# Layer 1 of a hybrid decoder step: half the keys for prompt tile 0, the prompt before the samples, the short convolution and one pair's key pages on Pool

### What does this kernel compute?

```python
def prompt_dsa(q, k, v, qi, ki, wi):          # one block of 128 queries at a time
    ...
        sc = indexer_scores(qib, wib, ki)
        sc = jnp.where((key_pos[None, :] <= qpos[:, None])[None], sc, NEG)
        _, idx = lax.top_k(sc, topk)
        valid = idx <= qpos[None, :, None]
        return sparse_attend(qb, k[bi, idx], v[bi, idx], valid)
...
def sample_dsa(q, k, v, qi, ki, wi, cache_k, cache_v, cache_kidx, page_table):
    ...
    ki_past = cache_kidx[page_table].reshape(bd, past, IDX_DIM)
    ...
    _, idx = lax.top_k(sc, topk)
    ...
    k_sel = jnp.where(from_past, cache_k[page, off].astype(k.dtype), k[bi, nidx])
    v_sel = jnp.where(from_past, cache_v[page, off].astype(v.dtype), v[bi, nidx])
...
def short_conv_mixer(din, bg, cg, prev, conv_w):
    y, new_buf = causal_dw_conv(cg * din, prev, conv_w)
    return bg * y, new_buf
```

### What does the change do?

Prompt tile 0 now sees only keys 0 to 127 (`SEEN`), in the indexer's scores, the choice, the attention scores, the exponentials, the turns and the weighing, and each tile has a buffer of its own for its probabilities. TensorE does tile 0's scores behind the third channel group of the gate, tile 1's right behind it, and tile 0's turns ahead of pair 0's keys. The convolution and its gate leave VectorE for Pool, which does them after the value pages of two samples; ScalarE waits for them in `turn_prompt(0)`, and TensorE before the samples' output projection. Pair 3's key pages are issued by Pool, and SyncE issues pairs 2, 1, 0. The last replacement of the choice is left out.

```diff
-            for q in PAIRS:
+            for q in (2, 1, 0):
                 if q == 2:
                     sp.wait_ge(sem("dots_mm"), 4)
...
                 if count == 1:
+                    pool.wait_ge(sem("dots_mm"), 4)
+                    for b in (6, 7):
+                        with pool.Fori(0, NPG // 4) as j4:
+                            pool.load(ids, pages.bitcast(I32)[0:1, ds(j4 * 4 + b * NPG, 4)])
+                            for u in range(4):
+                                page = pool.snap(ids[u], min_val=0, max_val=N_POOL - 1)
+                                pool.dma_start(k_pages[b][:, ds(j4 * 4 + u, 1), :],
+                                               inp["cache_k"][0, ds(page, 1)].rearrange("a p g d -> p a (g d)")
+                                               ).then_inc(sem(KEYS3[0]), 16)
                     rsqrt(qk_rs, qk_ms, 30, 8)
             pool.wait_ge(sem("cg_mm"), CA)
             load_values(4)
             load_values(5)
+
+            pool.wait_ge(sem("cd_ready"), 2 * CA)
+            pool.wait_ge(*reached("halo1_ready"))
...
+            for j in range(3):
+                w = vecA[:, :, 34 + j:35 + j]
+                own.mark(pool.tensor_tensor(tap_p if j else out_p, cd_p[:, :, j:j + SEQ], w.to_broadcast([P, CA, SEQ]), ALU.mult))
+                own.mark(pool.tensor_tensor(tap_s if j else out_s, cd_s[:, :, :, j:j + NT], w.unsqueeze(3).to_broadcast([P, CA, NB, NT]), ALU.mult))
+                if j:
+                    own.wait()
+                    own.link(pool.tensor_tensor(mix1T[:, 4:8, :], mix1T[:, 4:8, :], conv_tap, ALU.add))
+            own.wait()
+            for c in range(CA):
+                pool.wait_ge(sem("din_ready"), CA + c + 1)
+                ins = pool.tensor_tensor(mix1T[:, 4 + c, :], mix1T[:, 4 + c, :], bg[:, c, :], ALU.mult)
+            ins.then_inc(*reaches("conv_d_ready"))
             pool.wait_ge(sem("rotT_mm"), 8)
             pool.wait_ge(sem("kv_stored"), 16 * 9)
             load_values(6)
             load_values(7)
-            pool.wait_ge(*reached("conv_d_ready"))
...
+            def turn_prompt(i):
+
+                for g in range(2 + 2 * i):
+                    act.wait_ge(sem("pt_prompt_mm"), 2 * i + g + 1)
...
+                if i == 0:
+                    act.wait_ge(*reached("conv_d_ready"))
                 act.wait_ge(sem("pv_p_mm"), i + 1)
                 copy(mix1T[:, 0:4, P * i:P * i + P], bank(6, 4, P), "att_ready")
...
+            exp_prompt(0)
             turn_keys(1)
-            exp_prompt(0)
+            share_prompt(0)
+            exp_prompt(1)
             keep_scores(2)
+            turn_prompt(0)
+            share_prompt(1)
             turn_keys(0)
-            turn_prompt(0)
-            exp_prompt(1)
             keep_scores(3)
             turn_prompt(1)
             keep_scores(1)
...
+                if c == 2:
+                    pe.wait_ge(sem("cd_ready"), 2 * CA)
+                    scores_prompt(0)
...
+            scores_prompt(1)
             turn_keys(1)
-            pe.wait_ge(sem("s_p_taken"), 1)
+            pe.wait_ge(sem("s_p_taken"), 2)
             pe.wait_ge(sem("tails1_ready"), 2)
             pe.wait_ge(*reached("q_blk_ready"))
             scores(2)
+            turn_prompt(0)
             turn_keys(0)
-            scores_prompt(1)
-            turn_prompt(0)
-            pe.wait_ge(sem("s_p_taken"), 2)
             scores(3)
             turn_prompt(1)
             scores(1)
...
-            choose_halves({8: qk_sums, 12: qk_rotate, 14: short_conv, 17: pack_queries, 19: conv_gate,
-                           21: lambda: prompt_max(0), 24: lambda: prompt_probs(0), 27: lambda: prompt_max(1), 30: lambda: prompt_probs(1)})
+            choose_halves({8: qk_sums, 12: qk_rotate, 18: gated_inputs, 20: pack_queries, 21: lambda: prompt_max(0),
+                           24: lambda: prompt_probs(0), 26: lambda: prompt_max(1), 28: lambda: prompt_probs(1)})
```

More of the change, by code:

```diff
@@ L487, in step_program @@
         bg = at(MIX1, CA, T)
-        probs_p = at(B3, 8, SEQ)
+        probs_p = [at(FREE + 6 * T, 8, P), at(B3, 8, SEQ)]
+        SEEN = (P, SEQ)
+        conv_tap = at(ZB + 3 * 1092 + 12 * P, CA, T)
         probs_pT = at(HT, 8, 2, P)
@@ L592, in step_program @@
         RSTD = [1, 5, 6, 9]
-        VALUES = [("h_stored0", 64), ("h_stored1", 64), ("p_ssm_stored", 16), ("tails_stored", 192)]
+        KEYS3 = ("h_stored0", 64 + 2 * 16 * NPG)
+        VALUES = [KEYS3, ("h_stored1", 64), ("p_ssm_stored", 16), ("tails_stored", 192)]
         def hT3(i, g):
@@ L625, in step_program @@
                        "x_lo_ready", "tok_cleared", "ki_centred", "wsT_ready", "q_packed", "sc_p_taken", "work_s_ready",
-                       "rep_ready", "din_free", "cd_last_ready", "q_blk_ready", "conv_d_ready", "bias_s_ready", "x3_lo_p_ready", "x3_lo_ready", "routed_ready", "gap_ready", "over_ready"
+                       "rep_ready", "din_free", "cd_last_ready", "q_blk_ready", "bias_s_ready", "x3_lo_p_ready", "x3_lo_ready", "routed_ready", "gap_ready", "over_ready"
                        ],
@@ L629, in step_program @@
                        "e_gap_ready"],
-            "pool": ["ua_rstd_ready", "x_skip0_ready", "x_skip1_ready", "x_skip2_ready"],
+            "pool": ["ua_rstd_ready", "x_skip0_ready", "x_skip1_ready", "x_skip2_ready", "conv_d_ready"],
             "tensor": ["paramsT_mm", "dtT_mm", "mean_mm", "dt_mm", "tails_u_mm", "tails_xs_mm", "cum_mm", "var_mm", "tails_xp_mm", "rstd_mm", "dA_sum_mm", "inter_mm",
@@ L826, in _ @@
         def _(pool):
+            own = Own(pool, sem("pool_step"))
             def load(dst, src, signal):
@@ L916, in _ @@
             load_values(5)
+            pool.wait_ge(sem("cd_ready"), 2 * CA)
+            pool.wait_ge(*reached("halo1_ready"))
+            out_p, out_s = mix1T[:, 4:8, 0:SEQ], mix1T[:, 4:8, SEQ:T].rearrange("p c (b t) -> p c b t", b=NB)
+            tap_p, tap_s = conv_tap[:, :, 0:SEQ], conv_tap[:, :, SEQ:T].rearrange("p c (b t) -> p c b t", b=NB)
+            for j in range(3):
[10 more added lines that the diff above has]
+            ins.then_inc(*reaches("conv_d_ready"))
             pool.wait_ge(sem("rotT_mm"), 8)
@@ L1192, in _ @@
                     act.wait_ge(sem("sc_p_ready"), 1)
-                act.activation(relu_p.rearrange("p a b -> p (a b)"), psum[:, 512 * (3 + 2 * i):512 * (5 + 2 * i)],
+                act.activation(relu_p[:, :, 0:SEEN[i]], psum[:, 512 * (3 + 2 * i):512 * (5 + 2 * i)].rearrange("p (h k) -> p h k", h=4)[:, :, 0:SEEN[i]],
                                ACT.Relu).then_inc(sem("relu_p_ready"), 1)
@@ L1243, in exp_prompt, with share_prompt @@
                 for h in range(8):
-                    ins = act.activation(probs_p[:, h, :], probs_p[:, h, :], ACT.Exp, bias=nmx[:, h:h + 1],
+                    ins = act.activation(probs_p[i][:, h, :], probs_p[i][:, h, :], ACT.Exp, bias=nmx[:, h:h + 1],
                                          scale=HD ** -0.5, accum_out=sums[:, h:h + 1])
                 ins.then_inc(sem("exp_p_ready"), 1)
-            def turn_prompt(i):
+            def share_prompt(i):
                 act.wait_ge(sem("rsum_p_ready"), i + 1)
                 for h in range(8):
-                    ins = act.activation(probs_p[:, h, :], probs_p[:, h, :], ACT.Copy, scale=rsum[:, h:h + 1])
+                    ins = act.activation(probs_p[i][:, h, :], probs_p[i][:, h, :], ACT.Copy, scale=rsum[:, h:h + 1])
                 ins.then_inc(sem("probs_p_ready"), 1)
-                for g in range(4):
-                    act.wait_ge(sem("pt_prompt_mm"), 4 * i + g + 1)
-                    copy(probs_pT[:, 2 * g:2 * g + 2], bank(TURN2[g % 2], 2, 2, P), "pt_prompt_ready")
+            def turn_prompt(i):
+                for g in range(2 + 2 * i):
+                    act.wait_ge(sem("pt_prompt_mm"), 2 * i + g + 1)
+                    if i:
+                        copy(probs_pT[:, 2 * g:2 * g + 2], bank(TURN2[g % 2], 2, 2, P), "pt_prompt_ready")
+                    else:
+                        copy(probs_pT[:, 4 * g:4 * g + 4, 0, :], bank(TURN2[g % 2], 4, P), "pt_prompt_ready")
+                if i == 0:
+                    act.wait_ge(*reached("conv_d_ready"))
                 act.wait_ge(sem("pv_p_mm"), i + 1)
@@ L1832, in _ @@
                     half = slice(64 * (h // 2), 64 * (h // 2) + 64)
-                    ins = mm(bank(3 + 2 * i + h // 2)[:, 256 * (h % 2):256 * (h % 2) + 256], qiT[half, h, P * i:P * i + P],
-                             kkT[half, 1, 0:SEQ], True, True)
+                    ins = mm(bank(3 + 2 * i + h // 2)[:, 256 * (h % 2):256 * (h % 2) + SEEN[i]], qiT[half, h, P * i:P * i + P],
+                             kkT[half, 1, 0:SEEN[i]], True, True)
                 ins.then_inc(sem("idx_p_mm"), 1)
@@ L1869, in turn_group @@
                 if n == 0:
-                    pe.wait_ge(sem(f"pages_in{q}"), 4 * 16 * NPG)
+                    if q == 3:
```

(62 more changed lines are left out.)

### What did one profiled run look like?

How to read it: one execution, slowest core, us unless ns; L and a number is a source line. 1 busy time by engine, 2 the same in 40 slices (tenths; PEclk the granted TensorE clock), 3 DMA queues, 4 the chain that set the end, 5 groups by cost and what they waited for, 6 DMA issues and landing times.

```text
span 1683.5 us, 21579 instructions
## 1 busy us (share of the span) xinstructions
PE 1573.3 (93%) x7970; PEld 1225.4 (73%) x7970; DVE 1214.7 (72%) x1558; ACT 832.4 (49%) x842; POOL 135.3 (8%) x214
## 2 busy tenths in 40 slices
PE   5999899699999899768989999999999999999997
PEld 4665645599999646544678888888888888888885
DVE  1996734544444469984488888788878888789886
ACT  2023420333332232463357776767667676776763
POOL 3001301000000001635300000000000000000000
PEclk9999899799999999889979999999999999999999
DMA  9340314565542322562539999999999999999994
GB/s 293 114 150 9 100 63 154 194 195 170 169 144 78 131 85 83 150 158 63 188 125 339 390 362 325 330 310 388 338 317 359 317 389 317 326 362 322 384 313 161
DMA packets 174483, 385.80 MB, mean 229 GB/s; under 512 B 29590, under 2 KB 78871, under 8 KB 174250
## 3 DMA queue, kind: packets, MB, share of 16 engines
q1 hardware_dynamic: 167042, 369.09, 62.6%
q0 software_dynamic: 7344, 15.38, 3.5%
HBM read 377.55 MB, written 7.19 MB: 229 GB/s over the span
## 4 chain that ended last, share of the span: by engine, by line
PE 80%; DVE 6%; SPq 5%; ACT 3%; issue 3%; DMA 2%; another core or an unknown queue 1%; POOL 0%; DVEq 0%; ACTq 0%
PE psum L1405 76%; SPq L741 3%; DMA arena<-e_w_in 2%; PE psum L2153 1%; DVE parts L2973 1%; ACT arena L956 1%; SPq L736 1%; DVE arena L3017 1%; SPq L738 1%; PE psum L1413 0%; PE psum L1618 0%; ACT zone L1252 0%; ACT parts L1331 0%; ACT zone L952 0%
## 5 line engine op out<-in xcount | busy, mean ns | idle before, releaser
L1405 PE MATMUL psum<-parts 128*128 128x512 f32 (+3 forms) x5100 | 1041.9, 366 | 21.9 <-DVE parts L2570 8.1
L1405 PEld LDWEIGHTS psum<-parts 128*128 128x128 f32 (+1 forms) x5100 | 871.7, 188 | 180.3 <-issue 18.2
L2973 DVE TENSOR_TENSOR parts<-arena,parts 128x2048 fp32r<-128x2048 f32 (+1 forms) x280 | 604.0, 2168 | 107.4 <-ACT parts L1331 106.0
L1331 ACT ACTIVATE parts<-arena 128x2048 fp32r<-128x2048 f32 (+1 forms) x280 | 509.7, 1822 | 219.4 <-PE psum L1405 214.1
L1405 PE MATMUL psum<-arena 128*128 128x320 f32 (+13 forms) x1312 | 280.8, 404 | 16.7 <-DVE zone L2768 9.4
L1405 PEld LDWEIGHTS psum<-arena 128*128 128x128 f32 (+3 forms) x1312 | 182.2, 178 | 110.7 <-issue 48.5
L1405 PE MATMUL psum<-arena,zone 128*128 128x512 f32 (+7 forms) x454 | 114.8, 531 | 5.0 <-ACT arena L956 1.4
L1130 ACT ACTIVATE parts<-arena 128x1024 fp32r<-128x1024 f32 x66 | 67.4, 1057 | 98.8 <-PE psum L1405 98.8
L956 ACT ACTIVATE arena<-psum 128x512 f32<-128x512 f32 (+6 forms) x108 | 58.8, 589 | 79.7 <-PE psum L2016 22.1
L2570 DVE TENSOR_TENSOR parts<-arena,parts 128x1024 fp32r<-128x1024 f32 x66 | 78.6, 1223 | 22.2 <-ACT parts L1130 22.2
L1405 PEld LDWEIGHTS psum<-arena,zone 128*128 128x128 f32 (+3 forms) x454 | 50.0, 162 | 58.3 <-issue 52.0
(11 more groups left out here) (395 smaller groups left out, 881.6 us busy)
## 6 DMA issues: line engine op xcount, KB each, us to landing
arena<-o_we_down SPq DMA_DIRECT2D x88, 1024.0 KB, 5.4
arena<-o_we_gate SPq DMA_DIRECT2D x64, 1024.0 KB, 6.1
arena<-o_we_up SPq DMA_DIRECT2D x64, 1024.0 KB, 5.4
arena<-o_we_gate SPq DMA_DIRECT2D x32, 768.0 KB, 4.3
arena<-o_we_up SPq DMA_DIRECT2D x32, 768.0 KB, 4.3
arena<-e_w_in SPq DMA_DIRECT2D x7, 2048.0 KB, 20.3
arena<-e_w_gate SPq DMA_DIRECT2D x11, 1024.0 KB, 5.5
arena<-e_w_up SPq DMA_DIRECT2D x11, 1024.0 KB, 8.0
```

What stands on the lines that cost most here:

```text
L1331: act.activation(hi_piece(i, words), raw_piece(i, words), ACT.Copy).then_inc(behind("piece_hi"), 1)
L1405: return pe.matmul(dst, w, m, start=start, stop=stop)
L2973: dve.tensor_tensor(lo_piece(i, words), raw_piece(i, words), hi_piece(i, words).bitcast(F32), ALU.subtract).then_inc(behind("piece_lo"), 1)
```

### What were the times without the change?

| | before |
|---|---|
| median of 3 runs | 1683.56 us |
| profiled execution, its own time / span | 1685.14 / 1683.5 us |
| PE busy | 1573.3 us (93%) |
| DVE busy | 1214.7 us (72%) |
| ACT busy | 832.4 us (49%) |
| POOL busy | 135.3 us (8%) |
| one choice round's maximum / replacement on DVE (31 of each) | 1231 / 1218 ns |
| longest DVE wait inside the rounds, at the second prompt scores | 6.63 us |

### What was predicted before the run?

SyncE's key pages were taken to bound the kernel; once moved, Pool's convolution (masks 3 us earlier) and its last value page (again about 3 us) limit the gain, giving 1680.0 us, range 1671 to 1687.

### Did it help?

The edit saved 0.63% of the run time.

The kernel after takes 1672.30 us, the median of 4 runs (1671.69 to 1673.67), beside 1683.19 us for the kernel before, whose fourth run is counted in here: the ratio is 0.9937, 95% interval 0.9923 to 0.9951, so 10.9 us are gained (8.2 to 13.0). The forecast of 1680.0 us had the direction, and a third of the size.

The account below looks back on a forecast made before the run.

Parts of the forecast that it names:

- SyncE's key pages set the end: Ahead of the sample queries' masks: SyncE issues eight samples' key pages from 612 us, the last landing at 718.9 + 2.2 us.
- 27 us to be gained at the keys: With one pair's key pages moved to Pool, the last keys land near 694 us and leave the path.
- The pages did land in time from Pool: Pool, idle from about 612 us, issues 32 key pages at 0.91 us each, 29 us, landing near 643.
- VectorE ends 20 us earlier, also off the path: VectorE's choice, relieved of several pieces of work, ends about 20 us earlier, near 740 us, and does not bound.
- the prediction had some 10: VectorE loses the convolution and gate, put at some 10 us.
- a wait of 6.6 us that is gone: VectorE's wait of 6.6 us, taken as one for the second prompt scores, was to go.
- Pool's 32 us for the convolution: On Pool after the value pages, from near 701 to 733 us: taps 15 us, additions 10, gates 6.
- the two waits that were to limit the gain to 3 us: ScalarE's copy of tile 0's attended values waits for Pool's convolution; the last weighing for Pool's last value page; each leaves 3 us.
- the last value page 3 us too early: Pool's last value page moves from 820 to about 825 us and lands near 827; the last weighing had begun at 830.6.
- The price of 4.07 us for a 128x1024 product: Pool's arithmetic was priced at 4.07 us for 128x1024, from the profile rows, giving about 32 us for convolution and gate.

### Why was the prediction right in direction and wrong in size?

**The main cause of the 10.9 us, in the kernel as changed, is the convolution and its gate leaving VectorE, some 8 us of it.** With these alone put back on VectorE, and everything else as changed, the kernel took 1679.94 us, 0.9991 of the kernel before (0.9978 to 1.0004), and the maximum of prompt tile 1's scores and the masks of the sample queries came 8.4 and 8.3 us later than in the changed kernel, counted from the transposes ahead of layer 1. In the changed kernel VectorE starts that maximum without a wait, at 712.86 us, so all that its list holds ahead of it counts. That hangs on the rest of the change, and the parts don't add up. With the key pages and the order around the last keys put back, and the convolution left on Pool, the kernel still took no more than 1672.91 us, 0.9943 (0.9927 to 0.9960), and there VectorE stood idle for 11.91 us ahead of the maximum: by the trace the convolution's 8.2 us would have fitted into that wait (an estimate; it was not run).

**Step that failed first: "SyncE's key pages set the end".** The chain of waits before did run through SyncE from 612 us to the last key at 721 us, and the prediction took that for 27 us to be gained at the keys. But a chain names only what came last, not by how much. TensorE's idle time for those keys was 2.9 us: the first prompt maximum on VectorE had held it until 712, and it could not have turned the last pair before 718. TensorE's timeline, before:

```profile
712.22 5.93 PE L1405 MATMUL psum<-arena 128*64 128x512 f32 x16 [7.28 <-DVE zone L2768]
...
721.13 6.92 PE L1874 MATMUL psum<-arena 128*128 128x128 f32 x32 [2.91 <-DMA arena<-cache_k]
```

With only the page move made, the kernel before took 1681.81 us against 1681.71, ratio 1.0001; with only the page move undone, the changed kernel kept its gain (0.9938). The pages did land in time from Pool, as predicted, 28 us for 32 of them.

**Second step that failed: "VectorE ends 20 us earlier, also off the path".** The 20 us were right (the choice rounds end at 729.5 us in place of 749.7) and the path was wrong. What counts is the maximum of tile 1's prompt scores, amid the choice rounds, and TensorE's and ScalarE's fixed order waits for it. It ended at 739.2 us before and at 717.5 us after. The 21.7 us are a start of the rounds 2.3 us earlier, 8.2 us of convolution and gate (the prediction had some 10), 2.1 us of the first maximum at half width, 2.6 us for one choice round less ahead of it, and a wait of 6.6 us that is gone. That wait was read as one for the second prompt scores, and only 2.1 us of it were: the scores ended at 729.98 us, and for 4.6 us more VectorE waited for the transposes of tile 0's probabilities (L1914), which had to leave the one buffer that both tiles shared. TensorE's and VectorE's timelines, before:

```profile
727.98 2.00 PE L1405 MATMUL psum<-zone 64*128 64x256 f32 x16
731.92 1.10 PE L1914 MATMUL psum<-arena,zone 128*128 128x128 f32 x8 [1.95 <-ACT zone L1252]
733.27 1.15 PE L1914 MATMUL psum<-arena,zone 128*128 128x128 f32 x8 [0.25 <-ACT arena L956]
```

```profile
734.55 2.29 DVE L2766 TENSOR_TENSOR zone<-psum,zone 128x2048 f32<-128x2048 f32 x1 [6.63 <-PE psum L1914]
```

The buffer for each tile, which the change brought along, took that part of the wait away. The new order puts 11.7 us of other work between that maximum and the masks (40.4 us in place of 28.6), so 10.0 us remain: the masks start at 757.8 us in place of 767.8. With the old order put back the kernel took 1667.74 us, 0.9922 (0.9893 to 0.9951): that order was no part of the gain.

**Third, a term that was mis-sized: Pool's 32 us for the convolution.** It measured 16.9 us, so neither of the two waits that were to limit the gain to 3 us came about: ScalarE's copy ran at 728 us, and Pool had finished at 717.8, and the last value page was issued at 809.0, 10 us ahead of its use. This mechanism was right and only the size was off: with the work doubled to some 34 us ScalarE waited 8.07 us, the last weighing waited for the last value page, and the kernel took 1683.54 us, 1.0018 of the kernel before (1.0003 to 1.0032). The prediction's own figures also put the last value page 3 us too early: 32 us of work in an idle time of 23.9 us move it from 820 to 828 us, not to 825. The price of 4.07 us for a 128x1024 product came from a group's mean over two instructions. The timeline of the kernel before, Pool and VectorE, shows them apart:

```profile
173.10 1.90 POOL L874 TENSOR_TENSOR zone<-zone,arena 128x1024 f32<-128x1024 f32 x1 [20.96 <-DVE arena L2397]
...
186.50 6.24 POOL L874 TENSOR_TENSOR zone<-zone,arena 128x1024 f32<-128x1024 f32 x1 [11.49 <-DVE arena L2397]
```

```profile
186.34 1.21 DVE L2407 TENSOR_TENSOR arena<-arena,zone 128x1024 f32<-128x1024 f32 x1
187.48 2.35 DVE L2416 TENSOR_TENSOR arena<-arena 128x1024 f32<-128x1024 f32 x2
189.75 1.21 DVE L2407 TENSOR_TENSOR arena<-arena,zone 128x1024 f32<-128x1024 f32 x1
190.89 1.27 DVE L2495 COPY arena<-psum 128x512 f32<-128x512 f32 x2
```

One had VectorE's two-operand products beside it for 4.4 us (186.50 to 190.9) and then took the usual 1.9 us; the other had none. During the convolution VectorE runs mostly maxima and replacements, and Pool's products take 1.90 to 1.92 us. The Trainium skill (SBUF — State Buffer, "Who interferes with whom") says that a VectorE instruction with two inputs in SBUF contends with a Pool instruction that reads SBUF, that the order of issue decides which of the two is blocked, and that a VectorE instruction with at most one input there, outside the two-port modes, doesn't contend; the traces agree, 6.24 beside 1.90 us. The Trainium skill (GPSIMD Engine Reference, 3.1) has 4497 ns for a Pool addition of 2048 fp32 elements, an estimate of 2.8 us for 1280 of them; the trace has 2.90 us.

**Where luck comes in.** The direction is owed to work that left VectorE, which the prediction held to be off the path, and not to the keys. The time was to be limited by two waits for Pool, and neither came about. That 1672.3 us still lies inside the stated 1671 to 1687 is luck.

**What remains open.** Half the keys for tile 0 and the buffer for each tile were not undone by themselves. In the traces VectorE starts the first choice round of the samples 4.4 us sooner after the transposes ahead of layer 1 (70.4 us before and 69.9 with the page move alone, 65.9 after and 65.9 to 66.3 in all five variants of the changed kernel), and nothing but the half keys was changed in that stretch of VectorE's list; the first prompt maximum is 2.1 us shorter, and 4.6 us of waiting went with the shared buffer. How much of the gain hangs on these, beside the convolution, isn't shown; in the new order with the convolution on VectorE all the rest together came out as at most 3.7 us. Nor is it shown how much of the 10.9 us came by way of TensorE's granted clock; the 8.3 us that the convolution costs at the masks did not, for VectorE's own instructions make them up (6.5 us of taps and 1.7 us of gate).

### What carries over to other kernels?

An engine that fills the chain of waits may be only just the last to arrive: ask how long the waiting engine sat idle for it (2.9 us here, of a stretch of the chain that spanned 107) before a gain is booked. Look at a long instruction list of an engine that is never idle for the one result in its midst that others wait for, and move behind it, or off the engine, what nobody waits for. Put single parts of a change back, but don't add up what each is worth: the convolution was worth 8 us in the new order, and in the old one the engine that it left stood idle for longer than that. Ask of a wait which semaphore ended it: here 4.6 of 6.6 us were for a shared buffer, not for data. Price a move to Pool by single instructions beside the neighbours it will have, not by a group's mean.

### What did the runs show that was not expected?

The contention of Pool and VectorE also goes the other way. With the convolution and gate done twice on Pool, the last gates ran until 731.5 us beside sixteen small copies on VectorE, which took 4.81 us; in the changed kernel, with no Pool arithmetic beside them, they took 1.50 us. VectorE's timelines, of that run and of the changed kernel:

```profile
727.20 4.81 DVE L2842 COPY zone<-zone 64x16 f32<-64x16 f32 x16
```

```profile
729.50 1.50 DVE L2839 COPY zone<-zone 64x16 f32<-64x16 f32 x16
```

The choice rounds beside it, maxima and replacements of 128x1032, kept their 1.24 and 1.22 us. The key pages cost Pool 28.2 us for 32 (611.8 to 640.0), 0.88 us each, where SyncE needs 0.84 us.
